# Last up-projection tiles drained one at a time with their own semaphore, and a group of moving low halves placed behind the next weight's low half

**Trace summary.** How to read it: one execution, slowest core, us unless ns; L and a number is a source line. 1 busy time by engine, 2 the same in 40 slices (tenths; PEclk the granted TensorE clock), 3 DMA queues, 4 the chain that set the end, 5 groups by cost and what they waited for, 6 DMA issues and landing times.

```text
span 2428.6 us, 36767 instructions
## 1 busy us (share of the span) xinstructions
PE 2408.5 (99%) x16277; PEld 2372.4 (98%) x16277; DVE 1177.8 (48%) x919; ACT 805.8 (33%) x697; POOL 127.0 (5%) x60
## 2 busy tenths in 40 slices
PE   9999999999999999999999999999999999999998
PEld 8999999999999999999999899999999999999998
DVE  5444444444444447456585247444444444454445
ACT  5323233232232234343433434322323223233233
POOL 0000000000000001000000002000000000000001
PEclk9999999999999999999999999999999999999999
DMA  7444444444444444526253134444444444444441
GB/s 234 153 142 155 145 148 155 140 154 152 142 155 146 147 156 127 185 88 189 74 150 128 35 105 140 155 149 145 155 142 151 154 141 154 149 145 155 142 151 61
DMA packets 192457, 345.98 MB, mean 142 GB/s; under 512 B 10696, under 2 KB 33743, under 8 KB 192399
## 3 DMA queue, kind: packets, MB, share of 16 engines
q1 hardware_dynamic: 189232, 337.07, 42.6%
q0 software_dynamic: 2288, 7.60, 0.9%
q10 hardware_dynamic: 878, 0.45, 0.1%
HBM read 339.45 MB, written 5.65 MB: 142 GB/s over the span
## 4 chain that ended last, share of the span: by engine, by line
PE 95%; DVE 3%; ACT 1%; DMA 0%; issue 0%; POOL 0%; DVEq 0%; ACTq 0%; POOLq 0%
PE ps L1327 30%; PE ps L1328 30%; PE ps L1329 30%; DVE mov_lo L896 1%; DVE w_lo L879 1%; ACT work L692 0%; PE ps L1428 0%; PE ps L1764 0%; PE ps L1746 0%; PE ps L1576 0%; PE ps L1722 0%; PE ps L1592 0%; PE ps L1730 0%; PE ps L1831 0%; PE ps L1540 0%; PE ps L1727 0%
## 5 line engine op out<-in xcount | busy, mean ns | idle before, releaser
L1327 PE MATMUL ps<-mov_hi,w_hi 128*128 128x320 f32 x3568 | 1107.8, 310 | 3.5 <-DVE w_lo L879 2.5
L1329 PE MATMUL ps<-mov_hi,w_lo 128*128 128x320 f32 x3568 | 1103.1, 309 | 0.0
L1328 PE MATMUL ps<-mov_lo,w_hi 128*128 128x320 f32 x3568 | 1103.1, 309 | 0.0
L532 ACT CAST w_hi<-raw 128x2048 fp32r<-128x2048 f32 x312 | 595.0, 1907 | 1423.8 <-PE ps L1329 1422.6
L879 DVE TENSOR_TENSOR w_lo<-raw,w_hi 128x2048 fp32r<-128x2048 f32 x312 | 715.0, 2292 | 709.1 <-ACT w_hi L532 709.0
L1327 PEld LDWEIGHTS ps<-mov_hi,w_hi 128*128 128x128 f32 x3568 | 670.4, 188 | 7.4 <-issue 5.3
L1328 PEld LDWEIGHTS ps<-mov_lo,w_hi 128*128 128x128 f32 x3568 | 670.4, 188 | 0.4
L1329 PEld LDWEIGHTS ps<-mov_hi,w_lo 128*128 128x128 f32 x3568 | 670.3, 188 | 0.0
L1327 PE MATMUL ps<-h_hi,w_hi 128*128 128x320 f32 x1488 | 462.8, 311 | 4.7 <-DVE h_lo L968 4.7
L1328 PE MATMUL ps<-h_lo,w_hi 128*128 128x320 f32 x1488 | 462.5, 311 | 0.0
L1329 PE MATMUL ps<-h_hi,w_lo 128*128 128x320 f32 x1488 | 462.4, 311 | 0.0
(11 more groups left out here) (222 smaller groups left out, 792.3 us busy)
## 6 DMA issues: line engine op xcount, KB each, us to landing
raw<-in_ffn_w_up SPq DMA_DIRECT2D x88, 1024.0 KB, 5.1
raw<-in_ffn_w_down SPq DMA_DIRECT2D x88, 1024.0 KB, 5.0
raw<-in_ffn_w_gate SPq DMA_DIRECT2D x87, 1024.0 KB, 5.2
raw<-in_w_in SPq DMA_DIRECT2D x28, 1024.0 KB, 5.5
raw<-in_w_out SPq DMA_DIRECT2D x16, 1024.0 KB, 5.1
raw<-in_mla_w_uq SPq DMA_DIRECT2D x12, 256.0 KB, 4.1
raw<-in_w_in SPq DMA_DIRECT2D x4, 640.0 KB, 4.2
work<-in_x_prompt SPq DMA_DIRECT2D x8, 256.0 KB, 7.0
```

The source lines that it names most:

```text
L532: act.copy(w_hi[:, n % SPLIT_SLOTS, :], raw[:, n % RAW_SLOTS, :]).then_inc(hi_done, 1)
L1327: pe.matmul(out, w[0], x[0], start=first, stop=False)
L1328: pe.matmul(out, w[0], x[1], start=False, stop=False)
L1329: return pe.matmul(out, w[1], x[0], start=False, stop=last)
```

**Old kernel.**

| quantity | value |
|---|---|
| time, median of 3 runs | 2428.01 us (2427.67 to 2428.11) |
| profiled execution | 2430.65 us, span 2428.6 us |
| PE busy | 2408.5 us (99%), 16277 matmuls |
| DVE, ACT, POOL busy | 1177.8, 805.8, 127.0 us |
| drain of one up tile, DVE, L926 | 483 ns (x88) |
| weight low half, DVE, L879 | 2292 ns (x312) |
| weight high half, ACT, L532 | 1907 ns (x312) |
| mean granted TensorE clock | 0.996 |

**Reference program.**

```python
def _swiglu(x, w_gate, w_up, w_down):
    return (jax.nn.silu(x @ w_gate) * (x @ w_up)) @ w_down
...
        x = x + 0.5 * _swiglu(_rmsnorm(x, ffn1_norm[l]), ffn1_w_gate[l], ffn1_w_up[l], ffn1_w_down[l])
        y, st = _token_mix(_rmsnorm(x, mix_norm[l]), qpos, past, w_in[l], ...)   # z = h @ w_in, attention, @ w_out
        x = x + y
        x = x + 0.5 * _swiglu(_rmsnorm(x, ffn2_norm[l]), ffn2_w_gate[l], ffn2_w_up[l], ffn2_w_down[l])
    y = _rmsnorm(x, final_norm)
```

**Modification.** The drain of an up group on DVE now waits for each of its first three tiles by itself: PE counts the new semaphore `up_tile` when the last matmul of such a tile ends (in the last of the four units, for every part). In the loop the four drains stay together, in the same place of DVE's order. For the last part the low halves of `h` are interleaved with the drains, one tile behind them. In both places where a new stage begins, the fourth group of `mov_lo` is moved behind the low half of the weight that comes next.

```diff
--- before.py
+++ after.py
@@ -202,6 +202,7 @@
 
         silu_done = sem("silu_done")
         gate_scaled = sem("gate_scaled")
+        up_tile = sem("up_tile")
         h_tile = sem("h_tile")
         h_hi_done = sem("h_hi_done")
         h_lo_done = sem("h_lo_done")
@@ -919,12 +920,15 @@
                     dve.wait_ge(unit_used, s + 1 + 12 * i)
                     dve.tensor_tensor(wk3(F_GS, 4, T), bank4(g), R4, ALU.mult).then_inc(drained, 1)
 
-                def drain_up(s, i, g, part):
-                    dve.wait_ge(unit_used, s + 1 + 12 * i)
-                    dve.wait_ge(gate_scaled, PARTS * f + 1 + part)
-                    for k in range(4):
-                        dve.tensor_tensor(wk(F_H + T * k, T), bank4(g)[:, k, :], wk(F_GS + T * k, T),
-                                          ALU.mult).then_inc(h_tile if k < 3 else drained, 1)
+                def drain_up_tile(i, k):
+                    if k == 0:
+                        dve.wait_ge(gate_scaled, PARTS * f + 1 + i)
+                    if k < 3:
+                        dve.wait_ge(up_tile, 3 * PARTS * f + 3 * i + k + 1)
+                    else:
+                        dve.wait_ge(unit_used, u0 + 8 + 12 * i)
+                    dve.tensor_tensor(wk(F_H + T * k, T), bank4(g0 + 1)[:, k, :], wk(F_GS + T * k, T),
+                                      ALU.mult).then_inc(h_tile if k < 3 else drained, 1)
 
                 def h_lows(i):
                     dve.wait_ge(h_hi_done, H_STEPS * f + 1 + i)
@@ -939,9 +943,8 @@
 
                 for j in range(8):
                     next_lo(u0 + j)
-                    if f == 1 and j == 0:
-                        moving_lo(2, 2, G_F2)
-                        moving_lo(2, 3, G_F2)
+                    if f == 1 and j < 2:
+                        moving_lo(2, 2 + j, G_F2)
                     if f == 0 and j < 3:
                         x_tiles_lo(j + 1)
                     if j == 2:
@@ -950,8 +953,9 @@
                         if f == 0:
                             x_spread_out()
                         drain_gate(u0 + 3, 0, g0)
-                drain_up(u0 + 7, 0, g0 + 1, 0)
                 with dve.Fori(0, PARTS - 1) as i:
+                    for k in range(4):
+                        drain_up_tile(i, k)
                     for j in range(12):
                         s = u0 + 8 + j
                         next_lo(s, i)
@@ -961,12 +965,20 @@
                             drain_gate(s, i, g0 + 2)
                         if 4 <= j < 8:
                             drain_down(s, i, g0 + 3 + j - 4, j - 4)
-                    drain_up(u0 + 19, i, g0 + 7, i + 1)
-                for k in range(4):
+
+                def last_h_low(k):
                     sl = slice(T * k, T * k + T)
                     dve.wait_ge(h_hi_done, H_STEPS * f + PARTS + k)
                     dve.tensor_tensor(h_lo[:, sl], wk(F_H + T * k, T), h_hi[:, sl].bitcast(F32),
                                       ALU.subtract).then_inc(h_lo_done, 1)
+
+                for k in range(3):
+                    drain_up_tile(PARTS - 1, k)
+                    if k > 0:
+                        last_h_low(k - 1)
+                last_h_low(2)
+                drain_up_tile(PARTS - 1, 3)
+                last_h_low(3)
                 for q in range(4):
                     s = u0 + FFN_UNITS - 4 + q
                     next_lo(s)
@@ -978,7 +990,6 @@
                 if f == 0:
                     next_lo(U_Z)
                     moving_lo(1, 2, G_MIX)
-                    moving_lo(1, 3, G_MIX)
                 else:
                     scale_y(3)
 
@@ -1053,6 +1064,8 @@
                 for j in range(4):
                     if z % 3 or j:
                         next_lo(U_Z + 4 * z + j)
+                    if z == 0 and j == 1:
+                        moving_lo(1, 3, G_MIX)
                     if z == 0 and j == 2:
                         norm(1, 4 * ((GR_Z + 1) % 2))
                     if z in (3, 6):
@@ -1328,7 +1341,8 @@
                 pe.matmul(out, w[0], x[1], start=False, stop=False)
                 return pe.matmul(out, w[1], x[0], start=False, stop=last)
 
-            def unit(n, i, g, gi, moving, first, last, tiles=4, tile_ready=None, frees=False, between=None):
+            def unit(n, i, g, gi, moving, first, last, tiles=4, tile_ready=None, frees=False, between=None,
+                     tile_done=None):
 
 
 
@@ -1351,6 +1365,8 @@
                     ins = triple(out[:, m, :], w, moving(k), first and k == 0, last and k == UK - 1)
                     if frees and m == 0 and k == 0:
                         ins.then_inc(unit_used, 1)
+                    if tile_done is not None and m < tiles - 1 and k == UK - 1:
+                        ins.then_inc(tile_done, 1)
                 ins.then_inc(unit_used, 1)
 
             def mov(q):
@@ -1366,7 +1382,7 @@
                     ins = pe.matmul(ps[:, bank, 0:T], ones[:, :], wk(F_ACC + T * a, T), start=(a == 0), stop=(a == 3))
                 ins.then_inc(sum_ready, 1)
 
-            def from_x(u, i, g, gi, e=None):
+            def from_x(u, i, g, gi, e=None, tile_done=None):
 
                 for q in range(4):
                     if e is not None:
@@ -1374,7 +1390,7 @@
                         if q == 3:
                             pe.wait_ge(drained, g)
                             add_up(2, 4 * ((g + 1) % 2))
-                    unit(u + q, i, g, gi, mov(q), q == 0, q == 3)
+                    unit(u + q, i, g, gi, mov(q), q == 0, q == 3, tile_done=tile_done if q == 3 else None)
 
             def first_from_x():
 
@@ -1406,13 +1422,13 @@
                     from_x(u0, 0, g0, 0, 2)
 
                     pe.wait_ge(mean_ready, 2)
-                from_x(u0 + 4, 0, g0 + 1, 0)
+                from_x(u0 + 4, 0, g0 + 1, 0, tile_done=up_tile)
                 with pe.Fori(0, PARTS - 1) as i:
                     from_x(u0 + 8, i, g0 + 2, 6 * i)
                     pe.wait_ge(h_lo_done, H_STEPS * f + 1 + i)
                     for q in range(4):
                         unit(u0 + 12 + q, i, g0 + 3 + q, 6 * i, hidden, True, True)
-                    from_x(u0 + 16, i, g0 + 7, 6 * i)
+                    from_x(u0 + 16, i, g0 + 7, 6 * i, tile_done=up_tile)
                 for q in range(4):
                     unit(u0 + FFN_UNITS - 4 + q, 0, g0 + FFN_GROUPS - 4 + q, 0, hidden, True, True,
                          tile_ready=(lambda k: pe.wait_ge(h_lo_done, H_STEPS * f + PARTS + k)) if q == 0 else None)
```

**After the run.** The edit hardly moved the run time (-0.32%).

The kernel after takes 2422.3 us (median of 8 executions, 2419.79 to 2423.0) against 2429.19 us before (8 executions, 2427.64 to 2430.85, among them the three whose median was 2428.01 us): a ratio of 0.9968, 95% interval 0.9959 to 0.9977, or 6.9 us. The traced execution after took 2419.79 us with a span of 2417.7 us; it is the shortest of the eight. PE is busy for 2404.5 us of it (before 2408.5), with the same 16277 matmuls.

What follows compares the result with a forecast made beforehand. The prediction took PE, busy for 99% of the span, to bound the kernel. It summed 4.7 + 3.1 + 2.5 = 10.3 us, nearly all on the path setting the end, and forecast 2417.8 us, range 2415.5 to 2421.5 us.

Steps and rivals of the forecast that it cites:

- two waits for the first low half of h: Behind each SwiGLU's last up unit: PE's two waits, 4.7 us, should vanish with three tiles drained during the unit.
- two waits for a weight's low half: At the two stage beginnings: PE's two waits, 2.5 us, all counted as gain.
- the clock term: Shortly after each wait for h: the half-clock stretches, 1.7 and 1.5 us, should vanish too; taken as 3.1 us.
- The moved group: At stage beginnings: moving the last four low halves brings the weight's forward 1.6 to 3.2 us, against 1.3 us waits.
- The strongest way to no gain: 66 tile signals each delay PE 0.148 us, 9.8 us together; time stays about 2427.5 us; within 0.2% given 0.06.

Runs made afterwards that it cites:

- a second series: The kernel after, unchanged, run and traced once more against the kernel before: 2422.52 us (7 executions) against 2430.13 us, ratio 0.997.

**Why the prediction was right in its direction and too large in its size.**

The forecast was a gain of 10.2 us, from 2428.01 to 2417.8 us, as a sum of 4.7 us (two waits for the first low half of h), 2.5 us (two waits for a weight's low half) and 3.1 us (a stretch at half the clock, 1.2 GHz, behind each wait for h); the three add up to 10.3 us. Measured were 6.9 us, to 2422.3 us; a second series gave 7.6 us. The time is 0.8 us above the upper end of the range given, 2421.5 us. The gain is just inside the 6.5 to 12.5 us that the range means from 2428.01 us, since the kernel before took 2429.19 us with more executions. That it fell inside is due to the width of the range, not to the sum.

**The main cause of the gain is the four waits, and it is shown.** Between the end of the first SwiGLU's last up unit and the last stage (the row sums at the end of the program and what follows them), two executions without any half-clock stretch there, one of the kernel before and one after, differ by 1484.58 - 1476.09 = 8.49 us, and the after trace has none of the four waits. With the drains by tile alone this stretch is 5.45 us shorter, with the moved groups alone 3.04 us; the two add up to 8.49 us. So the two changes are independent, and each removes the waits that it was counted for.

**The waits were sized a little too small.** The list of waits gives 4.7 + 2.5 = 7.2 us. From matmul to matmul the gaps were 2.66, 1.59, 1.57 and 2.66 us where 0.15 us is usual, 7.9 us in all, and the first matmul behind a gap is slower by another 0.08 us, 0.3 us in four. The last 0.25 us are a fifth wait that the prediction did not have: at one place in attention PE waited for ACT, 0.50 us from matmul to matmul before and 0.25 us after. It goes with the drains by tile and stays with the moved groups alone; why is not shown.

**The step that failed is the clock term, 3.1 us.** The one trace of before had half-clock stretches behind both waits for h, and the prediction counted them as part of every execution. A second trace of the same kernel had the same two waits of 2.35 us and the full clock behind both; its execution was 2.0 us shorter (2428.65 against 2430.65 us), and from the first SwiGLU's last up unit to the last stage it was 3.01 us shorter. The kernel with the moved groups alone, which keeps both waits, had the full clock behind them too. Of 46 executions of before 22 were long (2430.27 us or more) and 24 short; if all the long ones carry such stretches, as the one traced does, the term was worth about half on the mean.

The term was also taken off a base that did not hold it. The trace that it was read from took 2430.65 us, a long execution; the three executions behind the 2428.01 us took 2427.67 to 2428.11 us, all short. Without the term the same sum gives 2428.01 - 7.2 = 2420.8 us, and with the measured 8.49 us in place of 7.2 us it gives 2419.5 us. The shortest execution after, which has the full clock from the first SwiGLU's last up unit to its last matmul, took 2419.79 us.

**A loss that the prediction did not have came at the other end.** The kernel after has the half clock in its last stage in the traced execution of 2422.99 us, 1.9 us of it, and not in that of 2419.79 us (another 1.2 us between the two lie ahead of the first SwiGLU's last up unit); 12 of its 15 executions lie at 2422.05 us or above. In that stage PE sums rows by matmuls of one column. With these matmuls widened to 128 columns the traced execution kept the full clock there, and the median of five was 2420.96 us although the sums themselves took 1.05 us longer. That agrees with the narrow matmuls as the cause and does not show it: the kernel after was not timed beside that run, and both traces of before have the same narrow matmuls at the full clock. With the two long waits of before filled with matmuls instead, the kernel took 2429.49 us against 2429.23: nothing was won, five of ten executions were still long, and the traced one, a long one, had the lower clock in the last stage. So a long execution need not have its half clock behind the two waits.

The Trainium skill, "TensorE: Matmul & The Clock Gate", section "What's actually happening", says that the clock has the levels 1.2 and 2.4 GHz and is set by what PE did in windows that run freely and are not aligned with the kernel's start. The traces agree with the two levels (granted 0.50 to 0.51 in the slow stretches, 1.00 outside), and that the same kernel with the same waits shows the half clock in one execution and not in the next fits the free alignment; no run here shows the windows themselves.

**What stays open** is why after has the half clock at the end in most executions and before in neither of its two traces. The alignment of the whole program against such a window could do it, but that was not tried.

**The moved group did what was forecast, with some luck in the margin.** Half of the eight moving low halves (`mov_lo`) that DVE computes ahead of the weight's low half was put behind it, and the estimate was that this brings the weight's low half forward by 1.6 to 3.2 us. It was about 1.9 us (1.93 us for the moved group), against 1.4 us of wait. Of the eight, which took 6.49 us before, a single one takes 3.25 us, beside a POOL addition of 3.21 us that starts 0.31 us ahead of it; the other seven take about 0.5 us each. So the four that moved were the cheap ones, and the margin was half a microsecond. The Trainium skill, "SBUF — State Buffer", section "SBUF: two separate sides", says that a VectorE operation with two SBUF inputs and a GpSimd operation that reads SBUF exclude each other for a whole instruction; the two durations here agree with that.

**The strongest way to no gain did not come.** It was that each of the 66 signals by which PE reports a finished tile delays PE by one matmul, 9.8 us together. From the start of the second SwiGLU's row sums to its last up matmul, with 33 of the 66 signals between, PE took 2377.48 - 1495.05 = 882.43 us before and 2370.39 - 1487.97 = 882.42 us after.

**What to carry to other kernels.**

Where PE is busy for 99% of the span, read its waits one by one: a wait for a producer that starts when the group ends goes away if the producer works tile by tile, and a wait behind a block of other work goes away if the part of the block that is needed last is put behind it. Count the waits in full, from matmul to matmul. Count a half-clock stretch that follows a wait only as often as executions show it, and take it off only a time whose executions have it: here the trace was of an execution 2.6 us longer than the median. Look at more than one trace, or at the granted clock of every execution, and then at the stages with small matmuls, where the loss can turn up instead. The granted clock needs care at the start of the program: in the second trace of before it reads 1.00 between 13 and 16 us, where the matmuls start 0.27 us apart, as they do in the first trace at 0.50.

**What the runs showed of the hardware that was not expected.**

- The same two PE waits of 2.35 us were followed by about 3 us at 1.2 GHz each in one execution of the kernel before and by the full 2.4 GHz in another. The price of both stretches together was 3.01 us.
- Matmuls of one column, 24 in 2.4 us, were followed in some executions by a half-clock stretch of some 10 us that cost 1.9 us. With 128 columns they took 2.9 to 3.0 us and no such stretch was seen in the one trace. That the narrow matmuls bring it is not shown.
- One `mov_lo` of 128x320 on DVE took 3.25 us beside a POOL addition of 3.21 us, where its neighbours took about 0.5 us.
